# A hybrid attention and recurrence layer: own-token and output projections from unsplit fp32 weights, in alternating halves of the array

### What is the reference?

```python
def hybrid_mixer(h, w_in, idx_k_g, idx_k_b, attn_norm_g, lower_bound, hgrn_norm_g, w_out):
    proj = jnp.einsum('btd,de->bte', h, w_in)
    aq, ak, av, ag, iq, ik, iw, hq, hf, hi, hg = split_columns(proj)
    o_attn = sparse_attention(aq, ak, av, iq, ik, iw, idx_k_g, idx_k_b)
    o_attn = rms_norm(o_attn, attn_norm_g) * jax.nn.silu(ag)
    o_hgrn = rms_norm(hgrn2(hq, hf, hi, lower_bound), hgrn_norm_g).reshape(B, T, HGRN_WIDTH)
    o_hgrn = o_hgrn * jax.nn.silu(hg)
    mixed = jnp.concatenate([o_attn, o_hgrn], axis=-1)
    return jnp.einsum('bte,ed->btd', mixed, w_out)
...
h = h + hybrid_mixer(rms_norm(h, mix_norm), ...)
y = rms_norm(h, final_norm)[:, N_META:]
```

### What was edited?

The 40 steps of the own-token projections and the 16 steps of the output projection multiply the loaded fp32 weights as they are: one fp32 multiplication a step, with 64 stationary columns (`hT_own`, which VectorE now writes, or `mixed`), written to partitions 0 to 63 for an even `k` and 64 to 127 for an odd one. The 28 chunks of these projections are no longer split, and the split of the mixed rows is gone. The own tile of `hi` and `av` keeps the old form, from `hT_pair`. The lists of all engines are ordered anew; of these the new list of TensorE is shown, with the last lines of the old one.

```diff
+UNSPLIT = OWN_ONLY + OUT
...
 PE_PLAN = """
...
-probT_own, probT 1, pv 0, av 3 5, av 4 5, av 3 6, ag 0, av 4 6, ag 1-2, probT 2, av 3 7, av 4 7, ag 3, pv 1
-probT 3, pv 2, pv 3, pv_own, ag 4-7, asum, o0 0-1, qT ag, mixAT, o0 2, o1 0-1, o0 3, o1 2, o0 4-6, o1 3, o0 7
-o1 4-7
+hi 1 0, hi 0 0, hi 2 0, hi 1 1, hi 3 0, hi 2 3, hi 0 3, hi 3 2, hi 0 1, hi 1 2-3, hi 3 3, hi 1 5, hi 2 4, hi 3 4
+hi 1 4, hi 2 1, hi 0 5, hi 2 2, hi 0 4, hi 0 2, hi 2 5, hi 0 6, hi 3 6, hi 1 6, hi 0 7, hi 3 1, hi 2 6, hi 4 0
+hi 4 3, hi 4 2, hi 4 1, hi 4 5, hi 4 4, hi 1 7, hi 4 6-7, hi 2 7, ikw 0, hi 3 5, hi 3 7, R 0, ikw 1, ikw 4-5
+iq 0-1, R 1, ikw 6, iq 2-6, hf 0 1 0, iq 7, ikw 3, ikw 2, ikw 7, hf 0 0 0-1, hf 0 0 3, ikT, qT iq, hf 0 1 3
+hf 1 0 0, hf 1 0 2, hf 0 1 2, hf 1 0 4, hf 0 1 1, hf 0 1 5, hf 0 0 4, hf 0 1 6, hq 0, hf 0 0 6, hq 1, hf 1 0 6
+hf 0 0 2, hf 0 0 5, hf 0 1 4, hf 0 0 7, hf 1 0 1, hf 0 1 7, kiT, hq 2, hf 1 0 3, hf 1 1 0, hf 1 1 2, hf 1 0 5
+index 0, index 1, hf 1 0 7, hf 2 0 0, hf 1 1 1, hf 2 0 3, hf 1 1 6, index 2, hf 2 0 6, hf 1 1 4, hq 3, index 3
+hf 2 0 1, hq 4, hf 2 1 0, hf 1 1 3, hf 2 1 2, hf 2 1 5, hf 1 1 5, hf 1 1 7, hf 2 0 2, hf 2 1 3, hf 2 0 5
+hf 2 0 4, hq 5, hf 2 0 7, hf 2 1 6, hf 3 0 0, hf 3 0 4, hf 3 0 1, hf 3 1 0, hf 3 1 3, hf 3 1 2, hf 2 1 1
+hf 3 0 2, hf 3 1 4, hf 2 1 4, hf 3 1 5, hf 2 1 7, hf 3 0 6, hf 3 0 5, hf 3 0 3, hf 3 0 7, hf 3 1 1, hf 3 1 6-7
+ak 0 0 0, hq 6, ak 0 1 0, ak 0 0 1, hq 7, ak 0 0 4, ak 0 1 4, ak 0 1 3, ak 0 1 5, ak 0 1 2, ak 0 0 5, qT hq
+aq 0, ak 0 1 1, aq 1, ak 1 0 0, ak 0 0 3, ak 1 0 4, kdT 1, ak 0 0 2, kdT 0, ak 1 0 2, ak 1 0 5, ak 0 0 6, kdT 3
+kdT 2, ak 1 0 6, aq 2, ak 0 0 7, ak 0 1 6, state 0, state 1, ak 1 0 1, state 2, ak 0 1 7, piece 0, aq 3, state 3
+ak 1 1 0, ak 1 1 6, ak 1 1 5, ak 1 0 3, ak 2 0 0, ak 1 0 7, aq 4, ak 2 0 5, ak 1 1 2, piece 1, ak 1 1 1
+ak 1 1 4, piece 2, piece 3, ak 2 0 1, aq 5, ak 2 0 2, aq 6, ak 2 1 0, ak 1 1 3, ak 1 1 7, piece 4, ak 2 1 6
+ak 2 1 4, ak 2 0 6, piece 5, ak 2 0 3, piece 6, aq 7, ak 3 0 0-1, ak 3 0 3, ak 2 1 3, ak 2 0 4, ak 2 0 7
+ak 2 1 2, ak 2 1 5, ak 2 1 1, ak 2 1 7, ak 3 1 0, hout, ak 3 1 6, ak 3 0 6, av 0 0, ak 3 0 5, ak 3 1 3, ak 3 1 2
+ak 3 0 4, ak 3 1 4, ak 3 0 2, ak 3 1 5, qT aq, ak 3 0 7, ak 3 1 1, av 0 3, av 0 1, ak 3 1 7, av 0 2, av 0 4
+av 1 0, av 0 6, av 2 0, av 0 5, hg 0, av 2 1, av 1 6, av 1 3, score 0, av 0 7, av 1 4, av 2 2, av 1 2, av 3 0
+hg 1, score 1, hg 2, av 1 5, av 3 4, av 2 3, av 1 1, hg 3-4, av 2 5, av 1 7, hg 5, score 2, av 3 2-3, hg 6-7
+av 4 0, score 3, av 4 6, qT hg, av 4 2, ag 0, av 4 5, av 4 1, av 2 4, probT 0, av 3 5-6, av 2 6, probT_own
+av 2 7, probT 1, av 4 4, mixHT, av 4 3, pv 0, av 3 1, ag 1, av 4 7, ag 2-3, probT 2, av 3 7, probT 3, pv 1, pv 2
+pv 3, pv_own, ag 4-7, o1 0, asum, o1 1-2, qT ag, mixAT, o0 0-7, o1 3-7
...
+HIGH_SLOT, HIGH_TURN, HIGH_FORMER = slots_of(SPLIT, [c for c in CHUNKS if c[0] not in UNSPLIT])
...
-        hT_own = sb("hT_own", [P, KC, 2 * OWN], F32R)
+        hT_pair = sb("hT_pair", [P, KC, 2 * OWN], F32R)
+        hT_own = sb("hT_own", [P, KC, OWN])
...
-            mixT = sb("mixT", [P, KC, 2 * OWN], F32R, where=r)
...
-                    act.activation(mixT[:, 4 * half:4 * half + 4, 0:OWN], mixed[:, half, :, :], ACT.Copy).then_inc(mixhi.sem, 1)
...
+                    dve.tensor_scalar(hT_own[:, k, :], xT[:, k, OWN0:NT], gain_x[:, k:k + 1], None, ALU.mult).then_inc(s_own, 1)
+                    dve.wait_ge(s_own, keys(ON_DVE, "hT").index(k) + 1)
...
-                    dve.tensor_tensor(mixT[:, ks, OWN:P], mixed[:, half, :, :], mixT[:, ks, 0:OWN].bitcast(F32),
-                                      ALU.subtract).then_inc(mixlo.sem, 1)
...
@@ -1174,15 +1159,20 @@
                 first, last = k == 0, k == KC - 1
                 if first:
                     banks(u).wait_free(pe, u)
+                c = chunk_of(g, k)
                 if g in OUT:
                     if k in (0, KC // 2):
-                        mixlo.wait(pe, 1 if k == 0 else 0)
-                elif g in OWN_ONLY or i == OWNT:
-                    once("ownT", lambda: pe.wait_ge(s_ownT, 2))
+                        tr.wait_freed(pe, ("mixHT",) if k == 0 else ("mixAT",))
+                elif g in OWN_ONLY:
+                    once(("own", k), lambda: pe.wait_ge(s_own, keys(ON_DVE, "hT").index(k) + 1))
+                elif i == OWNT:
+                    once("pair", lambda: pe.wait_ge(s_pair, 2))
                 else:
                     once(("hhi", k), lambda: hhi.wait(pe, k))
-                c = chunk_of(g, k)
-                once(("whi", c), lambda: whi.wait(pe, c))
+                if g in UNSPLIT:
+                    once(("raw", c), lambda: pe.wait_ge(s_loaded[RAW_SLOT[c]], 16 * (RAW_TURN[c] + 1)))
+                else:
+                    once(("whi", c), lambda: whi.wait(pe, c))
 
                 def w_low():
                     once(("wlo", c), lambda: wait_lo(pe, c))
@@ -1193,8 +1183,15 @@
                 w = IKW if g == "ikw" else 512
                 kq = k - CHUNK_KS[g][c[1]][0]
                 w = slice(kq * w, (kq + 1) * w)
+                b = bank(banks(u), u)
+                if g in UNSPLIT:
+                    a = mixed[:, row_chunk(g, k) // 4, row_chunk(g, k) % 4, :] if g in OUT else hT_own[:, k, :]
+                    side = SIDES[k % 2][1]
+                    ins = pe.matmul(b[side, :], a, raw(c)[:, w], start=k < 2, stop=k >= KC - 2)
+                    if last:
+                        ins.then_inc(banks(u).sem, 1)
+                    return ins, c
                 m_hi, m_lo = high_part(c)[:, w], low_part(c)[:, w]
-                b = bank(banks(u), u)
                 if g == "ikw":
                     ins = three(b[0:IKW, :], m_hi, m_lo, hT_hi[:, k, NMETA:NT], hT_lo[:, k, NMETA:NT], first, last,
                                 h_low, w_low)
@@ -1208,7 +1205,7 @@
                                 w_low, h_low)
                 else:
 
-                    a = (mixT if g in OUT else hT_own)[:, row_chunk(g, k), :]
+                    a = hT_pair[:, k, :]
                     pe.matmul(b, a, m_hi, start=first, stop=False)
                     w_low()
                     ins = pe.matmul(b, a, m_lo, start=False, stop=last)
```

More of the change, by code:

```diff
@@ L101 @@
 PE_PLAN = """
[L102 to L116, removed]
@@ L117 @@
-av 2 1, av 0 6-7, av 2 2, score 1, av 2 3, av 3 0-1, av 1 6-7, hg 0-2, av 3 2, hg 3-4, av 4 0, score 2, hg 5
-av 2 4, hg 6, score 3, av 2 5, hg 7, av 2 6, av 3 3, probT 0, qT hg, av 4 1-3, av 2 7, av 4 4, mixHT, av 3 4
-probT_own, probT 1, pv 0, av 3 5, av 4 5, av 3 6, ag 0, av 4 6, ag 1-2, probT 2, av 3 7, av 4 7, ag 3, pv 1
-probT 3, pv 2, pv 3, pv_own, ag 4-7, asum, o0 0-1, qT ag, mixAT, o0 2, o1 0-1, o0 3, o1 2, o0 4-6, o1 3, o0 7
-o1 4-7
+hi 1 0, hi 0 0, hi 2 0, hi 1 1, hi 3 0, hi 2 3, hi 0 3, hi 3 2, hi 0 1, hi 1 2-3, hi 3 3, hi 1 5, hi 2 4, hi 3 4
@@ L122 @@
+av 2 7, probT 1, av 4 4, mixHT, av 4 3, pv 0, av 3 1, ag 1, av 4 7, ag 2-3, probT 2, av 3 7, probT 3, pv 1, pv 2
+pv 3, pv_own, ag 4-7, o1 0, asum, o1 1-2, qT ag, mixAT, o0 0-7, o1 3-7
 """
 ACT_PLAN = """
-hT 0, high hi 0, high hi 1, high hi 2, hT 1, hT 2, high ikw 0, hT 3, high iq 3, hT 4, high hi 3, norm 4, high hi 4
-hT 5, norm 3, hT 6, hT 7, norm 0, high iq 2, norm 1, high iq 1, high iq 0, R 0, out hi 1, norm 2, out hi 4
-high hf 2, high hf 0, out hi 0, out hi 3, R 1, high hf 1, out iq, high hf 3, high hq 3, high hq 2, out hi 2
@@ L127 @@
[L127 to L131, removed]
@@ L132 @@
-high hg 3, score 0, high ag 1, high ag 2, high o0 3, score 1, score 2, score 3, out hg, qT hg, high o1 0, probT 0
-high ag 0, probT_own, high o1 1, high ag 3, mix 1, out av 2, probT 1, high o0 0, out av 4, probT 2, out av 3
-probT 3, high o0 2, high o0 1, attn, out ag, high o1 2, qT ag, mix 0, high o1 3, low 0, low 1, final 0, final 1
+high hi 1, hT 0, high hi 0, hT 1, hT 3, high hi 2, hT 2, high hi 3, hT 4, hT 5, high hi 4, high ikw 0, hT 6
+norm 4, hT 7, norm 3, norm 0, norm 1, high hf 2, out hi 1, norm 2, high hf 1, out hi 4, R 0, high hf 0, R 1
@@ new lines @@
+out hi 0, out hi 3, out hi 2, out iq, floor, high hf 3, ikT, qT iq, kiT, high ak 1, index 0, index 1, high ak 0
+spread 0, index 2, index 3, summed, spread 1, high ak 2, spread 2, spread 3, out hq, high ak 3, qT hq, logs
+kdT 1, kdT 0, kdT 3, kdT 2, decays, out ak 0 0, high av 1, qexp, out ak 0 1, S, high av 0, out ak 1 0
+out ak 1 1, kswap 0, out ak 2 0, out aq, high av 2, high av 3, out ak 2 1, hout, out ak 3 0, qT aq, ksplit 0
+out ak 3 1, ksplit 1, kswap 1, out av 0, biases, ksplit 2, ksplit 3, score 0, score 1, out av 1, out hg, score 2
@@ L135 @@
+score 3, qT hg, probT 0, probT_own, out av 2, probT 1, out av 4, probT 2, out av 3, probT 3, attn, out ag, qT ag
+low 0, low 1, final 0, final 1
 """
 DVE_PLAN = """
-lo hi 0, hT 0, hT 1, lo hi 1, lo hi 2, hT 2, hT 3, lo hi 3, hT 4, hT 5, lo hi 4, hT 6, hT 7, lo iq 2, lo ikw 0
-lo iq 1, own hi, lo iq 0, floor, lo hf 1, lo hf 2, lo hf 0, rope iq, lo hf 3, ikmul, lo hq 0, ikvar, qT iq, iktwo
```

(46 more changed lines are left out.)

### What did one profiled run look like?

How to read it: one execution, slowest core, us unless ns; L and a number is a source line. 1 busy time by engine, 2 the same in 40 slices (tenths; PEclk the granted TensorE clock), 3 DMA queues, 4 the chain that set the end, 5 groups by cost and what they waited for, 6 DMA issues and landing times.

```text
span 196.8 us, 2887 instructions; the slowest of 8 cores (194.1 to 196.8 us)
## 1 busy us (share of the span) xinstructions
PE 172.0 (87%) x1032; PEld 145.3 (74%) x1032; DVE 137.8 (70%) x238; ACT 105.9 (54%) x164; POOL 44.5 (23%) x46
## 2 busy tenths in 40 slices
PE   0079998999699999995999999999999999998940
PEld 0047776777499889984999898798887887797730
DVE  0064363252989999989999959998559769278861
ACT  2087485839852535485792413079414966784351
POOL 4004108000020500040050293912370004001020
PEclk9999999999999999997599999999999999999996
DMA  6799999597960420559130322234500755576002
GB/s 158 241 297 245 231 364 309 171 320 273 257 210 2 129 84 3 201 170 342 39 107 0 110 108 47 87 104 139 202 14 3 245 182 213 169 189 180 0 0 53
DMA packets 10877, 30.50 MB, mean 155 GB/s; under 512 B 2208, under 2 KB 2784, under 8 KB 10864
## 3 DMA queue, kind: packets, MB, share of 16 engines
q1 hardware_dynamic: 10736, 30.06, 49.6%
q10 hardware_dynamic: 128, 0.27, 0.8%
HBM read 29.79 MB, written 0.26 MB: 153 GB/s over the span
## 4 chain that ended last, share of the span: by engine, by line
PE 60%; DMA 14%; DVE 9%; issue 5%; SPq 5%; ACT 3%; POOL 1%; POOLq 0%; DVEq 0%; ACTq 0%
PE psum L1164 12%; PE psum L1167 11%; PE psum L1170 11%; DMA x_t<-tokens 8%; DMA w_raw<-w_chunks 6%; PE psum L1212 6%; PE psum L1214 6%; SPq L528 5%; PE psum L1160 4%; DVE w_lo L513 3%; PE psum L1304 2%; PE psum L1290 2%; PE psum L1341 2%; PE psum L1259 2%; DVE small L920 1%
## 5 line engine op out<-in xcount | busy, mean ns | idle before, releaser
L513 DVE TENSOR_TENSOR w_lo<-w_raw,w_hi 128x1024 fp32r<-128x1024 f32 (+2 forms) x38 | 46.0, 1229 | 26.6 <-ACT w_hi L683 26.6
L683 ACT ACTIVATE w_hi<-w_raw 128x1024 fp32r<-128x1024 f32 (+2 forms) x46 | 46.1, 1026 | 17.3 <-DMA w_raw<-w_chunks 8.3
L1164 PE MATMUL psum<-hT_hi,w_hi 128*128 128x264 f32 (+1 forms) x136 | 41.0, 301 | 0.5 <-DVE f L901 0.5
L1170 PE MATMUL psum<-hT_hi,w_lo 128*128 128x264 f32 (+1 forms) x136 | 39.9, 293 | 0.6 <-DVE w_lo L513 0.6
L1167 PE MATMUL psum<-hT_lo,w_hi 128*128 128x264 f32 (+1 forms) x136 | 39.9, 293 | 0.0
L513 POOL TENSOR_TENSOR w_lo<-w_raw,w_hi 128x1024 fp32r<-128x1024 f32 x8 | 21.1, 2639 | 82.3 <-ACT w_hi L683 82.3
L1164 PE MATMUL psum<-w_hi,hT_hi 128*128 128x512 f32 (+1 forms) x64 | 26.6, 416 | 10.9 <-ACT w_hi L683 10.9
L1164 PEld LDWEIGHTS psum<-hT_hi,w_hi 128*128 128x128 f32 (+1 forms) x136 | 25.7, 189 | 2.8 <-DVE f L901 0.7
L1167 PEld LDWEIGHTS psum<-hT_lo,w_hi 128*128 128x128 f32 (+1 forms) x136 | 25.6, 189 | 1.6
L1170 PEld LDWEIGHTS psum<-hT_hi,w_lo 128*128 128x128 f32 (+1 forms) x136 | 25.5, 188 | 1.5 <-DVE w_lo L513 0.8
L1167 PE MATMUL psum<-w_lo,hT_hi 128*128 128x512 f32 (+1 forms) x64 | 26.3, 410 | 0.0
(11 more groups left out here) (187 smaller groups left out, 264.4 us busy)
## 6 DMA issues: line engine op xcount, KB each, us to landing
w_raw<-w_chunks SPq DMA_DIRECT2D x43, 512.0 KB, 5.5
xT<-tokens_t SPq DMA_DIRECT2D x8, 264.0 KB, 9.1
x_t<-tokens SPq DMA_DIRECT2D x3, 512.0 KB, 15.5
w_raw<-w_first SPq DMA_DIRECT2D x2, 256.0 KB, 5.1
x_t<-tokens SPq DMA_DIRECT2D x2, 256.0 KB, 11.7
x_t<-tokens SPq DMA_DIRECT2D x1, 320.0 KB, 15.2
w_raw<-w_ik SPq DMA_DIRECT2D x1, 288.0 KB, 8.6
kcos<-t_kcos SPq DMA_DIRECT2D x1, 264.0 KB, 6.4
```

The source lines that it names most:

```text
L513: return eng.tensor_tensor(low_part(c), raw(c), high_part(c).bitcast(F32), ALU.subtract)
L683: act.activation(high_part(c), raw(c), ACT.Copy).then_inc(whi.sem, 1)
L1164: pe.matmul(dst, a_hi, m_hi, start=first, stop=False)
L1170: return pe.matmul(dst, a_lo, m_hi, start=False, stop=last)
```

### How long did it take before?

| | |
|---|---|
| time, median of 3 runs | 199.28 us (198.97 to 204.25) |
| profiled execution, slowest core (span) | 196.8 us (all cores 194.1 to 196.8) |
| PE busy | 172.0 us (87%), 1032 multiplications in the records |
| PEld busy | 145.3 us (74%) |
| DVE busy | 137.8 us (70%) |
| ACT busy | 105.9 us (54%) |
| POOL busy | 44.5 us (23%) |
| mean granted TensorE clock, core 2 | 0.975 |
| HBM read | 29.79 MB |
| chain that ended last, by engine | PE 60%, DMA 14%, DVE 9%, issue 5%, SPq 5%, ACT 3% |

### What was expected?

TensorE was taken as the bound where most changed steps stand; +10 to +19 us less 6 to 7 us gave about +4 to +12 us, so 204 us, with a range of 189 to 215 us.

### Did it help?

Change in run time: +3.0%.

The changed kernel takes 204.69 us (median of 5 runs) beside 199.35 us of the kernel before in the same comparison: the ratio is 1.0295, with a 95% interval of 1.024 to 1.0349. It is slower. The profiled execution has a span of 202.7 us on its slowest core, beside 196.8 us.

A forecast was written before the change was run, and what follows sets the result against it.

The forecast's parts named there:

- That TensorE is the bound where most of the steps stand: Between 140 and 160 us TensorE is busy 20.00 of 20 us, VectorE and ScalarE have time left.
- That one fp32 multiplication of 512 columns takes about 0.89 us, and neighbours in opposite halves overlap: On TensorE: one fp32 step estimated 0.89 us, replacing 0.47 us; overlapping pair in opposite halves costs about what it did.
- That about 41 turns cost 10 us more, and the changes of array shape up to 9 us: TensorE: about 41 turns of 0.89 us, 36 us against 26 us; about 30 visits to halves, up to 9 us.
- That the kernel gets 6 to 7 us back, 5 from TensorE's waits and 1 to 2 from the tail: 5 us off TensorE's waits in the first 100 us, 1 to 2 us at the tail, without mixed rows' split.
- The way to the other side: Lone half-array step costs about 0.45 us, freed 60 us close first-half waits: about 190 us; faster by over 2%: chance 0.30.
- That the halves might not overlap at all: In TensorE's array, neighbours in opposite halves do not overlap at all; the time is about 215 us.

### Why was the prediction right in its sum, and which terms were off?

The forecast was 204 us, slower, with a range of 189 to 215 us; measured were 204.69 us against 199.35 us. The main cause of the slowdown is that many of the unsplit fp32 steps (26 of 56, and 24 of the 40 own-token steps) have no neighbour in the other half of the array, so half of it idles for the time of a whole step, while TensorE is the bound. When the even steps were moved to stand directly before their odd partners and nothing else was changed, the kernel took 193.37 us, 11.3 us less, and the own-token steps covered 22.1 us of TensorE instead of 33.9 us. In what follows a turn is one step, or two neighbours in opposite halves, and a visit is an unbroken run of such steps between other work of TensorE.

**That TensorE is the bound where most of the steps stand:** it was. VectorE's busy time fell by 34.5 us and ScalarE's by 27.5 us, and the kernel became 5.3 us longer.

**That one fp32 multiplication of 512 columns takes about 0.89 us, and neighbours in opposite halves overlap:** both hold. A lone step lengthens the stream by 1.21 us, two neighbours by 1.22 us together, and 13 in a row by 0.48 us each. A turn by itself is 0.86 to 0.89 us of this.

**That about 41 turns cost 10 us more, and the changes of array shape up to 9 us:** the turns were counted right, though it is 26 of the 56 steps and not most of them that stand alone. The switching measures 0.32 to 0.35 us a visit in the timelines, with 31 visits at least 9.9 us, a little more than was allowed. Together that is 20 us. With the steps in blocks of four, and so only 11 visits instead of 20 with pairs, the kernel took 195.37 us, 2 us more than with pairs: a weight chunk was loaded later and rounded 4.1 us later, and TensorE waited for it. So the price of the switching is read from the timelines and is not shown by a total.

**That the kernel gets 6 to 7 us back, 5 from TensorE's waits and 1 to 2 from the tail:** this term was too small. About 14 us came back. TensorE's first multiplication starts at 7.44 us instead of 10.93 us on the slowest cores (2.4 us earlier by the median of the cores), and its other waits fell from 6.3 to 1.5 us: 8.3 us of waits, where 5 were allowed. The tail gave 0.3 us. One gain had no term at all: the stretch at half clock between 91 and 98 us is gone, which had cost 20 x 0.17 = 3.4 us (clock 0.83 from 80 to 100 us before, 1.00 after). These make 12.0 us, and some 2 us are not accounted for. The prediction gave the new orders no term of their own either. Runs did: with the unsplit steps in the old orders the kernel took 212.41 us, so the new orders are worth 6 to 8 us.

That the forecast lands within 1 us is luck. The cost came out just above the top of its range (20 us for 10 to 19) and the give-back at twice what was allowed, and the two misses cancel. The prediction's own terms, 10 to 19 us less 6 to 7, make +3 to +13 us (it wrote +4 to +12), and 204 us stands near the lower end of that.

**The way to the other side,** that a lone half-array step costs only about 0.45 us and the time is about 190 us, did not come: a lone step costs 1.21 us. That the halves might not overlap at all, with about 215 us, did not come either.

### What carries over to other kernels?

Work in one half of the array is worth its price only where the next instruction works in the other half: plan such steps as pairs or longer runs, and charge a visit (an unbroken run of such steps, here 0.32 to 0.35 us beside its work) and not only the multiplications. Taking some 57 us of work from VectorE and ScalarE did not by itself pay for dearer steps on TensorE, which is the bound here: in the old orders the kernel took 212.41 us, and 202.17 us with its steps in pairs, beside 200.14 us before. In these runs it paid only together with pairs and with orders that start TensorE earlier and keep it from waiting (193.37 us). How much of this the new orders would give with the old form of the steps was not measured. When a change has two parts, the four kernels of old and new for each part show more than either undone alone; here placing and orders were crossed so, form and orders were not.

### What did the runs show of the hardware that was not expected?

A wait of TensorE can cost more than its length. In the kernel before, some stretches of 1 us around 91 us read as follows (length; busy us and instructions of PE, PEld, DVE, ACT and POOL; granted clock; DMA share; GB/s):

```profile
88.00:89.00 1.00, 0.21 (x2) 0.05 (x1) 0.96 (x2) 0.90 (x2) 0.00 (x0) 1.00 0.83 247
...
90.00:91.00 1.00, 0.48 (x4) 0.26 (x3) 0.97 (x2) 0.38 (x1) 0.00 (x0) 1.00 0.85 263
91.00:92.00 1.00, 0.00 (x0) 0.00 (x0) 1.00 (x2) 0.41 (x1) 0.00 (x0) 0.64 0.94 369
92.00:93.00 1.00, 0.74 (x4) 0.71 (x4) 1.00 (x3) 0.98 (x2) 0.00 (x0) 0.50 1.02 414
...
97.00:98.00 1.00, 1.00 (x6) 1.00 (x6) 1.00 (x5) 1.00 (x2) 0.00 (x0) 0.50 0.00 0
98.00:99.00 1.00, 1.00 (x9) 0.95 (x8) 1.00 (x2) 0.98 (x3) 0.49 (x1) 0.94 0.00 0
```

TensorE stood still for 0.8 us before 89 us and for 1.8 us between 90 and 93 us. Within the second wait the granted clock fell to 0.50, that is 1.2 of 2.4 GHz, and it stayed there until 98 us though TensorE was busy again from 93 us. With the even steps moved to their odd partners, the clock of one core fell in the same way after a wait of 1.9 us, when TensorE was already at work again, and that core ended 3 us after the others. Not every wait did this: in the changed kernel TensorE waited 1.3 us until 184.1 us, and the clock reads 1.00 from 181 to 195 us. The Trainium skill, page "TensorE: Matmul & The Clock Gate", Part 1, says that TensorE's clock is halved by default and that activity releases it; the fall to 0.50 within a wait and the return to 0.94 with TensorE at work agree.

At the start of the changed kernel the granted clock reads 1.00, but the multiplications of 512 columns start 0.43 us apart, not 0.23 us as later:

```profile
9.39 0.63 PE L1149 MATMUL psum<-w_hi,hT_hi 128*128 128x512 f32 x1
9.82 0.63 PE L1152 MATMUL psum<-w_lo,hT_hi 128*128 128x512 f32 x1
10.25 0.63 PE L1155 MATMUL psum<-w_hi,hT_lo 128*128 128x512 f32 x1
```

The distance is the same 0.43 us where the kernel before had its clock at 0.50 (94.42 to 94.85 us). So the start runs at the slower level (1.2 GHz) and shows it only in the distances, and of the time by which TensorE starts earlier a part is run at that level.
